# The causal mask of an eight-core decoder block's attention: a product on GpSimd in place of sums on TensorE

## What was changed

The triangle in the constants becomes ones and zeros, the 256 matmuls go, and after the exponential of a diagonal pair GpSimd multiplies the same four 128x128 squares of `ET` with it, in place, in one instruction. The products with the values wait for that instruction in a diagonal pair, and for the exponential in all others.

```diff
+        MK = line(pool, "masked")
...
-                    if not diag:
-                        SC.then_inc(ins, n)
-                for n, h, qt, p in two:
-                    w = n % 2
-                    for kk in range(2 if p == qt else 0):
-                        for m in range(2):
-                            c0 = m * 512 + kk * 256
-                            yield pe.wait_ge(CBF[0], n=128, held=True)
-                            ins = nc.tensor.matmul(pw[w][:, c0:c0 + 128], lhsT=identb, rhs=tri, start=False, stop=True,
-                                                   skip_group_check=True)
-                    if p == qt:
-                        SC.then_inc(ins, n)
+                    SC.then_inc(ins, n)
...
             EX.then_inc(ins, n)
+            if diag:
+                spawn(pool_mask(n, e), 0)
...
+        def pool_mask(n, e):
+            e4 = ET[e][:, :].rearrange("p (x q) -> p x q", x=4)[:, :, 0:128]
+            keep01 = tri.unsqueeze(1).to_broadcast([128, 4, 128])
+            yield pool.wait_ge(EX[n], CBF[0], n=TT)
+            MK.then_inc(nc.gpsimd.tensor_tensor(out=e4, in0=e4, in1=keep01, op=ALU.mult), n)
...
-                yield lambda: EX.has(n)
                 diag = p == qt
+                shown = MK if diag else EX
+                yield lambda: shown.has(n)
...
-                            yield pe.wait_ge(EX[n], DV[g, kt], acc_was, *(bank_was.get(4 + q, ()) if blk == 0 and kt == 0 else ()),
+                            yield pe.wait_ge(shown[n], DV[g, kt], acc_was, *(bank_was.get(4 + q, ()) if blk == 0 and kt == 0 else ()),
...
-    cbf[:, CB_TRI:CB_TRI + 128] = np.where(idx[None, :] >= idx[:, None], 0.0, -1.0e6)
+    cbf[:, CB_TRI:CB_TRI + 128] = idx[None, :] >= idx[:, None]
```

## The computation

```python
def block(args):
    qblk, start = args                                                # (B,H,2,QB,d)
    s = jnp.einsum('bhcqd,bhckd->bhcqk', qblk, kh).astype(jnp.float32) * scale
    qpos = start + jnp.arange(Q_BLOCK)
    s = jnp.where(kpos[None, :] <= qpos[:, None], s, NEG)
    p = jax.nn.softmax(s, axis=-1)
    a = p[:, :, 0] - lam * p[:, :, 1]                                 # (B,H,QB,S)
    return jnp.einsum('bhqk,bhke->bhqe', a.astype(vh.dtype), vh)
```

## Baseline

| | |
|---|---|
| median of 3 runs | 2379.22 us |
| the profiled execution, its time / its span | 2377.47 us / 2376.4 us |
| spans of the 8 cores | 2371.4 to 2376.4 us |
| PE busy | 2326.5 us (98%) |
| DVE busy | 1208.0 us (51%) |
| ACT busy | 980.6 us (41%) |
| POOL busy | 143.5 us (6%) |
| share of the chain that ended last | PE 93%, ACT 3%, DVE 2% |

### Profiler output for the unedited kernel

How to read it: one execution, slowest core, us unless ns; L and a number is a source line. 1 busy time by engine, 2 the same in 40 slices (tenths; PEclk the granted TensorE clock), 3 DMA queues, 4 the chain that set the end, 5 groups by cost and what they waited for, 6 DMA issues and landing times.

```text
span 2376.4 us, 34749 instructions; the slowest of 8 cores (2371.4 to 2376.4 us)
## 1 busy us (share of the span) xinstructions
PE 2326.5 (98%) x13314; PEld 1116.6 (47%) x13314; DVE 1208.0 (51%) x2360; ACT 980.6 (41%) x1685; POOL 143.5 (6%) x165
## 2 busy tenths in 40 slices
PE   8999999999999999999999999899999999999999
PEld 3444444444444444454444555556654444444444
DVE  5784334585555552112444575567764655343344
ACT  4211110367667674134621487789961221101110
POOL 0000000230000000000000111112100000000000
PEclk9999999999999999999999999999999999999999
DMA  8321121252441423242102200111114421211203
GB/s 228 63 45 36 36 54 32 93 122 52 69 83 32 80 45 72 54 74 51 27 12 47 46 10 10 28 28 30 32 26 107 106 45 36 54 36 18 54 18 142
DMA packets 86494, 132.72 MB, mean 56 GB/s; under 512 B 71616, under 2 KB 72000, under 8 KB 74816
## 3 DMA queue, kind: packets, MB, share of 16 engines
q0 software_dynamic: 10512, 75.50, 18.0%
q1 hardware_dynamic: 75824, 55.00, 8.7%
HBM read 172.43 MB, written 16.78 MB: 80 GB/s over the span
## 4 chain that ended last, share of the span: by engine, by line
PE 93%; ACT 3%; DVE 2%; issue 1%; POOL 0%; DMA 0%; POOLq 0%; DVEq 0%
PE pw L810 23%; PE pw L738 12%; PE pw L1205 9%; PE pw L1154 7%; PE pw L1615 5%; PE pw L996 5%; PE pw L986 5%; PE pw L1005 4%; PE pw L1506 4%; PE pw L1555 3%; PE pw L1714 2%; PE pw L1413 2%; PE pw L1482 2%; PE pw L787 2%; PE pw L1120 1%; PE pw L1132 1%
## 5 line engine op out<-in xcount | busy, mean ns | idle before, releaser
L810 PE MATMUL pw<-hT,wbuf 128*128 128x512 bf16 x2624 | 598.2, 379 | 0.4 <-DVE hT L649 0.4
L810 PEld LDWEIGHTS pw<-hT,wbuf 128*128 128x128 bf16 x2624 | 256.7, 98 | 310.0 <-issue 0.8
L707 ACT ACTIVATE sgf<-pw 128x512 f32<-128x512 f32 x176 | 104.5, 597 | 701.5 <-PE pw L810 676.7
L738 PE MATMUL pw<-uu,wbuf 128*128 128x512 bf16 x1408 | 334.6, 379 | 0.6 <-DVE xT L721 0.6
L712 DVE TENSOR_TENSOR uu<-pw,sgf 128x512 bf16<-128x512 f32 x176 | 121.1, 691 | 269.1 <-PE pw L810 251.6
L1582 ACT ACTIVATE ET<-pw 128x1024 bf16<-128x1024 f32 x224 | 220.6, 1024 | 51.8 <-PE pw L1555 48.6
L738 PEld LDWEIGHTS pw<-uu,wbuf 128*128 128x128 bf16 x1408 | 137.6, 98 | 167.0 <-issue 1.6
L1154 PE MATMUL pw<-hT,wbuf 128*128 128x512 bf16 x768 | 186.6, 382 | 2.9 <-DVE sgR L959 2.9
L1615 PE MATMUL pw<-Vd,ET 128*128 128x129 bf16 x2176 | 169.4, 221 | 3.7 <-DVE dU L1633 1.9
L721 DVE SCALAR_TENSOR_TENSOR xT<-pw,xT 128x512 f32<-128x512 f32 x192 | 130.5, 689 | 77.8 <-PE pw L738 77.2
L1615 PEld LDWEIGHTS pw<-Vd,ET 128*128 128x128 bf16 x2176 | 134.2, 98 | 52.5 <-issue 42.5
(11 more groups left out here) (157 smaller groups left out, 2885.5 us busy)
## 6 DMA issues: line engine op xcount, KB each, us to landing
wbuf<-w_in POOLq DMA_DIRECT2D x26, 1024.0 KB, 10.7
wbuf<-w_ffn_in POOLq DMA_DIRECT2D x21, 1024.0 KB, 9.0
wbuf<-w_ffn_out POOLq DMA_DIRECT2D x10, 1024.0 KB, 8.9
xT<-x SPq DMA_DIRECT2D x8, 1024.0 KB, 13.5
xs<-xT SPq DMA_DIRECT2D x4, 2048.0 KB, 13.2
wbuf<-w_br_ret POOLq DMA_DIRECT2D x4, 1024.0 KB, 9.8
wbuf<-w_mem_kv POOLq DMA_DIRECT2D x4, 1024.0 KB, 10.8
x2l<-xs SPq DMA_DIRECT2D x2, 2048.0 KB, 14.5
```

The costliest lines, as they stand in the source:

```text
L738: ins = nc.tensor.matmul(bk(o), lhsT=wt[:, r * 1024 + c * 128:r * 1024 + (c + 1) * 128], rhs=uu[u][:, :], start=r == 0, stop=r == len(us) - 1)
L810: ins = nc.tensor.matmul(bk(p), lhsT=wt[:, c:c + 128], rhs=hs(t, k), start=k == 0, stop=k == KC - 1)
```

## On the chip

Change in run time: +0.29%.

The changed kernel is slower: a median of 2386.26 us over ten runs, against 2379.51 us before over ten. The ratio of the two is 1.0029, with a 95% interval of 1.0018 to 1.0041, or 7 us. Three executions of each kernel fell into a slower state of the chip (2537 to 2774 us); they are left out of the ratio, and all medians, ranges and spans from here on are of executions outside it: 2385.5 us after, 2379.1 before.

A forecast was written before the change was run, and what follows sets the result against it. TensorE was taken to bound the attention stage, busy 69.3 and 73.4 of 75 us in two windows. Less 14.7 us for the matmuls, plus 3.5 us coming back: 2379.2 - 14.7 + 3.5 = 2368.0 us, range 2361 to 2381 us.

The forecast's parts named there:

- The gain of 14.7 us from 256 matmuls less: On TensorE in the attention stage, 256 matmuls leave; at 0.23 us a diagonal pair, 64 pairs save 14.7 us.
- GpSimd has the room: GpSimd, busy 10 to 15 of 75 us in two attention windows, can take some 70 us of added multiplications.
- the 3 to 4 us for the mask's delay and VectorE's slowdown together: In attention, TensorE waiting for exponentials and VectorE slower beside GpSimd, delaying accumulator copies, give back 0.06 us a diagonal pair.
- the delay would be filled by other projections: Between exponential and products, other projections fill TensorE during the 1.1 us GpSimd instruction, hiding it in most diagonal pairs.
- the `ET` buffers leave room: An `ET` buffer is wanted again only four exponentials, some 4 us, after the masked one.
- The way named to a slower kernel: Mask's 1.1 us and semaphores unfilled before the products: TensorE waits 0.4 us a diagonal pair, 26 us return, 2390 us.
- The chance of 0.11 for slower: Whole kernel: chances of 0.74 for faster by over 0.2%, 0.15 for within 0.2%, 0.11 for slower.

## Review

### Why the prediction was wrong

**The main cause.** The changed kernel took 2385.5 us where 2368 was forecast: the mask on GpSimd gave back 21 us, not 3.5. Half of that, 10.5 us, is VectorE slowed beside GpSimd. Five short GpSimd multiplications in place of the full one, which hold the products back nearly as long (1.03 us against 1.18) in the same order of TensorE, VectorE and ScalarE, took 2374.1 and 2376.0 us, and one short one 2375.0 us. And the full multiplication on a copy that nobody waits for took 2378.6 us, 14 us more than no multiplication at all. It costs time where TensorE waits for VectorE to copy the accumulators: 9.2 us in all on a core with the full mask, 2.1 us with the five short multiplications. That is 7 of the 10.5 us; where the other 3 are spent was not isolated. Most of the other half, 8 to 9 us, is the order of the engines as it is fixed for a mask of 1.2 us: one short multiplication took 2375.0 us in it and 2365.8 in an order made for itself.

**The gain of 14.7 us from 256 matmuls less was right.** With neither the matmuls nor the mask the kernel took 2364.4 us, 15.0 us less than before, in an order of its own. Taking 0.23 us a diagonal pair from the starts of successive groups, and not the 25.4 us of busy time, was the right reading: the busy time would have promised 25 us.

**That GpSimd has the room was right and beside the point.** It was busy 30 of 75 us at most in the windows, and the products waited for it only 1.8 us in all.

**The step that failed is the 3 to 4 us for the mask's delay and VectorE's slowdown together, 0.06 us a diagonal pair.** The mask had been forecast to be hidden behind other projections in most pairs, with a small delay left of ScalarE and of VectorE's copies. What came back measured 21 us, 0.33 us a pair, in three steps from kernel to kernel: 1.4 us from no mask to a short one; 9.2 us from the short mask's own order to that made for the long one; 10.5 us from the short mask to the full one in the same order, which is VectorE. The medians of all cores' spans give 2.7, 8.0 and 11.6 us for the same steps. The order had no term in the prediction. The slowdown was seen in one row, a product of 1.61 us beside the squaring, and then priced as a small delay. What was not followed is who stands behind VectorE: the two accumulators have no spare, so the products of the next 256 queries wait until they are copied, and the copy stands in VectorE's queue among the operations that finish the queries before (L1661, L1664, L1673), four of each for every 512 queries of a head, all on SBUF operands. With the mask, one of these took 1.47 us in place of 0.28, the copy started behind it, and TensorE stood for 1.09 us. In all TensorE's wait for the copies went from 2.1 to 9.2 us on core 3; it was 2.1 with the five short instructions and 15.7 with the full one on a copy. Of the stage's 7.5 us more than before, at most 3.4 us are two more stretches at the lower granted clock, in a TensorE with more idle time.

**That the delay would be filled by other projections held only in part.** As executed it is hidden: the products hardly wait for the mask, and a mask held back by five short instructions costs no more than one. But it is hidden in an order that costs a short mask 8 to 9 us over one made for it. Where in that order they are lost was not isolated. The waits of core 3 differ most in the scores that wait for exponentials: 8.1 us with the short mask in the long mask's order, 2.1 us in its own. At most 1.7 us are the granted clock, at its lower level for 10.2 us of the stage in the one and 6.8 in the other.

**That the `ET` buffers leave room was right,** as far as one run tells: with six of them for six of the eight heads, and an order of its own, the kernel took 2386.2 us, no less than with four. And with neither matmuls nor mask the exponentials waited 8.2 us on core 3 for products that free their buffers, and that kernel was the fastest of all.

**The way named to a slower kernel,** a mask whose 1.1 us isn't filled, 0.4 us of waiting a diagonal pair and 2390 us, was near in size and wrong in kind: 0.33 us a pair were lost, but half of them to the neighbour on VectorE and almost none as a wait for the mask (1.8 us in all).

**The chance of 0.11 for slower** fell on what happened: 0.29% slower, and outside the range of 2361 to 2381 us.

### What to carry to other kernels

Before work goes to an idle GpSimd, look at what VectorE does in the same stretch: count its operations on SBUF operands, take the stretched ones from the trace (here 0.28 to 1.47 us), and ask which copy that frees a buffer stands behind them. VectorE's busy share, 61% and 74% in the two windows before the change, doesn't show this, since the loss is in the few copies that TensorE waits for. And where the order of instructions is fixed ahead by a model, an added latency can be paid in the order even when it is hardly waited for (here 8 to 9 us with 1.8 us or less of waiting); time the same instructions in both orders to see it.

### What the runs showed of the hardware

- A VectorE operation with two inputs in SBUF can be held by a large GpSimd multiplication until 0.15 us after that one's end. On core 7 of the changed kernel's trace 22 of the 128 scaled sums of 128x128 f32 (L1661) overlap a GpSimd multiplication: 18 of them, which started after it or at most 0.02 us ahead, took 1.10 to 1.30 us, each ending 0.15 us after it, and four that had started 0.12 to 0.23 us ahead took 0.35 us, as the others do. (How far ahead is enough is not settled: the operation of 1.47 us shown above had started 0.15 us ahead of the mask.) All 37 copies from PSUM (L1632) that overlap one took at most 0.43 us; the mean of all is 417 ns on core 3, 420 before.
- The Trainium skill, "SBUF — State Buffer", section "Who interferes with whom", says that a VectorE instruction with two SBUF inputs contends with a GpSimd instruction that reads SBUF and that one with at most one such input, outside VectorE's two-port modes, doesn't. By these durations of the scaled sums and of the copies the trace agrees.
- The harm goes with the size of the GpSimd instructions, or with what they move in all, and not with the time for which GpSimd is busy: the five small ones of 16 elements a partition each were busy for 65.9 us in all, near the 75.2 us of the full ones of 512, and the scaled sum stayed at 407 ns (409 before the change, 469 with the full mask). Whether 512 elements cut into small instructions would spare VectorE was not run; the five moved 80.
- A GpSimd multiplication of bf16 took in the mean 248 ns for 16 elements a partition and 1175 ns for 512, so about 1.9 ns an element beyond its start: (1175 - 248) / 496.
